# Splitting the products of the second feed-forward's output blocks into lower and upper 64 rows

## What was changed

For blocks named `w_ffn_down2`, `stream` hands over to a new function `row_tiles`. It takes a chunk (two halves, 4 k tiles) at a time. Each 128-row product becomes two products on 64 rows each, one on the array's lower and one on its upper 64 rows. In a first pass over the chunk the lower rows work for one token group and the upper rows for the other; then PE waits on a semaphore that its own last matmul counts up (`tiles_apart`), the token groups are exchanged, and a second pass over the same chunk does the other halves. The next chunk begins with the exchanged groups, without such a wait. Both halves' weights are waited for ahead of the chunk, `half_read` is counted up by 2 at its end, and the two steps of side work follow together.

```
+    def row_tiles(b):
+        v = m.acc[b.slot]
+        left_hi, left_lo = m.left[b.left]
+        groups = (0, 1)
+        for j in range(0, b.n, 2):
+            for h in (b.first + j, b.first + j + 1):
+                e.wait_ge(s["w_lo_done"], h + 1)
+            for kt in range(HALF_KT * j, HALF_KT * (j + 2)):
+                lanes.until(b.left, kt)
+                need(ready[b.left, kt])
+            for change in range(2):
+                if change:
+                    e.wait_ge(s["tiles_apart"], turn["apart"])
+                for kt in range(HALF_KT * j, HALF_KT * (j + 2)):
+                    h, i = b.first + kt // HALF_KT, kt % HALF_KT
+                    whi = m.w_hi[:, h % PART_SLOTS, i * BW:(i + 1) * BW]
+                    wlo = m.w_lo[:, h % PART_SLOTS, i * BW:(i + 1) * BW]
+                    first, last = kt == 0 and not change, kt == b.kn - 1 and bool(change)
+                    for n, (left, w) in enumerate(((left_hi, whi), (left_hi, wlo), (left_lo, whi))):
+                        for t, rows in ((groups[0], slice(0, 64)), (groups[1], slice(64, P))):
+                            mm = matmul(v[:, t, :], tile(left[:, kt, :], t)[rows], w[rows], first and n == 0, last)
+                if not change:
+                    mm.then_inc(s["tiles_apart"], 1)
+                    turn["apart"] += 1
+                    groups = groups[::-1]
+            mm.then_inc(s["half_read"], 2)
+            lanes.step()
+            lanes.step()
+
     def stream(b):
         if b.before:
             need((f"acc_freed{b.slot}", b.before))
+        if b.name == "w_ffn_down2":
+            row_tiles(b)
+            return
```

More of the change, by code:

```diff
@@ L433 @@
     *(f"x_landed{t}{j}" for t in range(2) for j in range(NB)), *(f"raw_landed{i}" for i in range(RAW_SLOTS)),
-    "w_hi_done", "w_lo_done", "half_read", "acc_freed0", "acc_freed1",
+    "w_hi_done", "w_lo_done", "half_read", "tiles_apart", "acc_freed0", "acc_freed1",
     "tile_turned", "tile_hi", "tile_lo", "row_total", "row_root", "pool_scaled",
@@ L575, in tensor_program @@
     bank_free = [None] * 4
-    turn = {"tile": 0, "task": 0, "hi": 0, "lo": 0}
+    turn = {"tile": 0, "task": 0, "hi": 0, "lo": 0, "apart": 0}
     head_ready = {}
```

## What the kernel has to compute

```
hf = rms_norm_2(x, g_ffn) @ w_ffn_in                 # 256 x 2048 by 2048 x 11264
x  = x + (silu(hf[..., :5632]) * hf[..., 5632:]) @ w_ffn_out   # 256 x 5632 by 5632 x 2048
```

## Baseline

| what | value |
|---|---|
| median of 3 runs | 2976.91 us (2976.75 to 2977.12) |
| the profiled execution | 2977.14 us, its span 2975.3 us |
| PE busy | 2955.7 us, 99% |
| weight loads (PEld) | 2464.2 us, 83% |
| DVE, ACT busy | 1643.1 us (55%), 1374.3 us (46%) |
| DMA | 187 GB/s |

### Profiler output for the unedited kernel

One profiled execution on the slowest core, in us unless ns is written; L12 is line 12 of the kernel. 1 busy time (PEld: TensorE's weight loads), 2 busy tenths in 40 slices (PEclk: granted clock), 3 DMA queues, 4 the chain that ended last, 5 costly groups with the idle time before them and its releaser, 6 DMA issues.

```text
span 2975.3 us, 33362 instructions
## 1 busy us (share of the span) xinstructions
PE 2955.7 (99%) x14022; PEld 2464.2 (83%) x14022; DVE 1643.1 (55%) x1886; ACT 1374.3 (46%) x1865; POOL 62.3 (2%) x104
## 2 busy tenths in 40 slices
PE   8999999999999999999999999999999999999999
PEld 8998778888887888888888788888888888888887
DVE  5666566556555554455555544555555555455554
ACT  5444444444554443444446555444454444344443
POOL 1000000000000000000001000000000000000000
PEclk9999999999999999999999999999999999999999
DMA  6455455555555655555555445455555555555554
GB/s 229 159 185 185 171 191 177 185 203 189 184 205 197 212 185 198 188 186 192 187 193 193 162 172 180 174 175 191 188 187 191 191 191 184 198 192 190 184 196 157
DMA packets 82805, 557.57 MB, mean 187 GB/s; under 512 B 9923, under 2 KB 10067, under 8 KB 17632
## 3 DMA queue, kind: packets, MB, share of 16 engines
q1 hardware_dynamic: 77184, 543.23, 51.6%
q0 software_dynamic: 2880, 7.91, 0.9%
q10 hardware_dynamic: 2592, 4.31, 0.5%
HBM read 553.30 MB, written 3.68 MB: 187 GB/s over the span
## 4 chain that ended last, share of the span: by engine, by line
PE 98%; DVE 1%; DMA 0%; ACT 0%; issue 0%; SPq 0%; DVEq 0%
PE acc L603 94%; PE misc L603 2%; PE misc L607 2%; DMA raw<-in_w_in 0%; DVE w_lo L1384 0%; ACT w_hi L969 0%; DVE u_lo L1390 0%; SPq L469 0%; DVE turned L1384 0%; DVE silu L1390 0%; ACT L950 0%; ACT av L953 0%; ACT mem_hi L953 0%; DVE lru_work L1384 0%; DVE drive L1384 0%
## 5 line engine op out<-in xcount | busy, mean ns | idle before, releaser
L1384 DVE TENSOR_TENSOR w_lo<-raw,w_hi 128x1024 fp32r<-128x1024 f32 x1032 | 1258.2, 1220 | 1060.2 <-ACT w_hi L969 1056.4
L969 ACT ACTIVATE w_hi<-raw 128x1024 fp32r<-128x1024 f32 x1032 | 1088.9, 1056 | 1216.6 <-PE acc L603 1207.3
L603 PE MATMUL acc<-w_hi,v_hi 128*128 128x512 f32 x1408 | 552.8, 393 | 0.0
L603 PE MATMUL acc<-w_hi,v_lo 128*128 128x512 f32 x1408 | 548.6, 390 | 0.0
L603 PE MATMUL acc<-w_lo,v_hi 128*128 128x512 f32 x1408 | 548.1, 389 | 0.0
L603 PE MATMUL acc<-w_hi,u_hi 128*128 128x512 f32 (+1 forms) x1248 | 495.3, 397 | 0.0
L603 PE MATMUL acc<-w_hi,u_lo 128*128 128x512 f32 (+1 forms) x1248 | 483.6, 388 | 0.0
L603 PE MATMUL acc<-w_lo,u_hi 128*128 128x512 f32 (+1 forms) x1248 | 482.7, 387 | 0.0
L603 PEld LDWEIGHTS acc<-w_hi,v_hi 128*128 128x128 f32 x1408 | 264.4, 188 | 55.9 <-issue 1.7
L603 PEld LDWEIGHTS acc<-w_hi,v_lo 128*128 128x128 f32 x1408 | 264.2, 188 | 55.9
L603 PEld LDWEIGHTS acc<-w_lo,v_hi 128*128 128x128 f32 x1408 | 264.5, 188 | 53.6
(11 more groups left out here) (314 smaller groups left out, 2848.0 us busy)
## 6 DMA issues: line engine op xcount, KB each, us to landing
raw<-in_w_gates SPq DMA_DIRECT2D x112, 1024.0 KB, 4.7
raw<-in_w_ffn_gate SPq DMA_DIRECT2D x88, 1024.0 KB, 4.7
raw<-in_w_ffn_up SPq DMA_DIRECT2D x88, 1024.0 KB, 4.7
raw<-in_w_ffn_down SPq DMA_DIRECT2D x88, 1024.0 KB, 4.6
raw<-in_w_in SPq DMA_DIRECT2D x68, 1024.0 KB, 4.7
raw<-in_w_out SPq DMA_DIRECT2D x32, 1024.0 KB, 4.7
raw<-in_w_branch SPq DMA_DIRECT2D x24, 1024.0 KB, 4.8
raw<-in_w_mem SPq DMA_DIRECT2D x8, 1024.0 KB, 4.7
```

The source lines that it names most:

```text
L603: return e.matmul(o, w, x, start=start, stop=stop, skip_group_check=True)
L969: e.activation(m.w_hi[:, n % PART_SLOTS, 0:HALF_KT * cols], m.raw[:, c % RAW_SLOTS, o * cols:(o + HALF_KT) * cols], ACT.Copy).then_inc(s[" ...
L1384: return e.tensor_tensor(o, a, b, op)
```

## Forecast, written ahead of the run

The prediction took PE's matmul count and spacing as the bound: 0 (pairs) + 20.7 (waits) + 1.3 (shapes) = +22.0 us on 2977.1 us, giving 2999 us. The range ran from 2980 to 3016 us and 6 us further.

## On the chip

The edit cost 0.62% of the run time.

The changed kernel takes 2994.89 us, median of 4 runs (2994.63 to 2997.16), against 2976.83 us for the kernel before in the same sessions: 18.1 us more, a ratio of 1.0062 with a 95% interval of 1.0046 to 1.0078. The forecast was 2999 us. The profiled execution took 2994.63 us, its span 2992.8 us.

What follows compares the result with a forecast made beforehand.

Steps and rivals of the forecast that it cites:

- The bound: Whole kernel: PE's matmul count and spacing set the end; every nanosecond added between two matmuls is paid in full.
- The pairs: `w_ffn_down2` products: two 64-row matmuls side by side take 227 ns, like one 128-row matmul; nothing gained or lost.
- the fixed 13.3 ns: Each PE matmul: the part of 227 ns not spent streaming columns; 14.1 us over 1056 matmuls, all splitting could remove.
- Rivals one, two and three: One, fixed 13.3 ns disappears: 2985 us, chance 0.20; two, loads bind: 3013, 0.14; three, halves not side by side: 3230, 0.09.
- The wait: Between a chunk's two passes, PE waits for its own last matmul: 0.47 us, 44 times, 20.7 us.
- That part of 4.8 us: Wait between passes: loads of the two halves taken in file; if not, the sum would be 4.8 us lower.
- the 5.9 that the prediction named as its sign: Mid-block chunk on PE: about 24 x 0.227 + 0.47 = 5.9 us, otherwise the prediction is wrong.
- the 0.36 us that the prediction itself set aside: Wait between passes: its cost per chunk if the two halves' loads would not go in file.
- The shape changes: PE switching between 128-row and 64-row instructions: 7 changes at 0.19 us, 1.3 us.
- The buffers: Two halves requested and returned at once: costed at nothing, since ACT and DVE prepare two halves during a chunk.
- The other side: Case for a lower time, rival four: fixed price goes and wait is cheap, 2973 us, chance 0.05.
- Rival four: `w_ffn_down2` blocks: fixed price goes and each wait costs only 0.19 us; 2973 us, chance 0.05.

Runs made afterwards that it cites:

- the ones with four banks: Changed kernel with its own PSUM bank for each row half and token group, no wait: by chunks 2987.25 us, by halves 2980.53 us.
- The first run with four banks: Changed kernel, chunk by chunk, with its own PSUM bank for each row half and token group, no wait: 2987.25 us.
- the run on whole rows: Kernel before, whole 128-row products, with PE waiting once a chunk for its own last matmul: 2991.26 us, ratio 1.0050.

## Afterwards

### Why the prediction was right, and where a size was off

**The bound.** Right. What was added between PE's matmuls moved the end by as much: 44 waits of 0.37 us by the chain and 7 shape changes of 0.2 make 17.8 us, measured 18.1. What was taken from PE without bringing its matmuls closer, the upper rows' products, saved 1.6 us.

**The pairs.** Right, at 227 ns. Splitting could only have taken away the fixed 13.3 ns, and the run of the lower rows alone and the ones with four banks show that it stays with each row half. Rivals one, two and three fall by the timeline: the distance is 0.227, not 0.213, 0.240 or 0.454.

**The wait.** The mechanism was right, the size was the one term off: 44 x 0.47 = 20.7 us forecast, 16.4 measured. The working had the load start 0.43 us after the last product (measured 0.44), pass in 0.11 (0.11), and then added 0.11 us because it read every row of the kernel before as loads in file. Here two loads take 0.19 us together, that is, they run side by side. That part of 4.8 us was wrong. A chunk in the middle of a block takes 5.81 us, near the 5.9 that the prediction named as its sign. The Trainium skill, page "TensorEngine Tiling (Array Packing)", section "Key Properties", has different tiles load weights in parallel, and the trace agrees: x2 in 0.19 us, twice in a row. No row of the kernel before has loads of two row halves, but a line beside the earlier trace rows speaks against loads in file wherever two parts of the array are loaded:

```profile
327.30 0.39 PE L603 MATMUL acc<-w_hi,u_lo 128*128 128x512 f32 x1
327.61 0.90 PEld L603 LDWEIGHTS misc<-probT,dv 128*64 128x64 f32 x12 [0.35 <-issue]
```

The groups by shape give the mean of these loads, 136 ns (columns as in the earlier trace rows):

```profile
L603 PEld LDWEIGHTS misc<-probT,dv 128*64 128x64 f32 x48 | 3.6, 136 | 1.4 <-issue 1.4
```

Twelve loads into two column parts take 0.90 us; in file, 0.11 us apart and 0.14 us for the last, they would take 11 x 0.11 + 0.14 = 1.35 us. So "every row of loads on PE shows them so" was a misreading: the earlier trace rows are loads into the whole array, and the four loads in the earlier trace rows go to one and the same row half (`diff` takes the halves in turn). The nearest row for two parts was the one above. With it, the wait comes to the 0.36 us that the prediction itself set aside, and the sum to 2994 us.

**The shape changes.** Right at 0.2 us. Into the first block, the timeline after reads:

```profile
2507.63 0.39 PE L603 MATMUL acc<-w_hi,v_lo 128*128 128x512 f32 x1
2507.94 0.19 PEld L603 LDWEIGHTS acc<-w_hi,f2hidden_hi 64*128 64x128 f32 x2 [0.35 <-issue]
...
2508.28 0.40 PE L603 MATMUL acc<-w_lo,f2hidden_hi 64*128 64x512 f32 x2
```

0.65 us from 2507.63 to 2508.28, where two distances are 0.45. The run without exchange and wait agrees with the sum but does not prove it: 1.3 us forecast for 7, 2.3 measured over the kernel before, with an interval from 0.6 us less to 4.8 us more than the kernel before.

**The buffers.** Right in the sum: PE's loads wait for `w_lo` for 6.6 us in 5 places, against 6.9 in 5 before. But the width of the cover had not been worked out. The first run with four banks paid for that: two more adds of DVE, 1.3 us a block, made PE wait about 1 us at six block starts.

**The other side.** Rival four needed a wait under 0.29 us and the fixed price gone; neither held.

### What to carry to other kernels

Splitting a product that already fills all 128 rows into two halves side by side bought no time on PE here: the same columns stream through each half, and the price per product stays. So the change has to earn its keep by something other than the count of products, and any wait that keeps the halves apart is paid in full where PE is the bound. A wait of PE for its own last matmul cost about 0.37 us with 512 columns; count such waits before writing them. Where other work of PE stands between that matmul and the wait, as the four transposes did in two places of the run on whole rows, the list of waits shows none; and where PSUM has room, a bank for each half and token group makes it needless. When you look for the row that prices a new overlap, take the one that has the same kind of overlap (two parts of the array), not the one that has the same kind of instruction. When work is handed back in larger pieces, look for the place where another engine's side work comes behind the same hand-back, and work out how much room it has.

### What the runs showed of the hardware that was not expected

Loads into the two row halves run side by side: two in 0.19 us, where loads into the whole array follow one another 0.11 us apart at the closest; the column parts of the window attention had shown the like. Taking 64 instead of 128 columns of weights made fp32r products of 512 columns start 0.230 us apart instead of 0.227, not closer, though a load took 0.13 us instead of 0.19. And going from 128 to 64 columns cost no shape change there: the first product with 64 columns followed the one before it at the usual distance in the timeline. The window attention's products of 64 columns carry the same `128*64` and do pay: from 327.30 to 327.61 (above) there are 0.31 us before even their first load starts, with nothing named that it waited for. What decides between the two was not tested.

```profile
2509.14 0.39 PE L603 MATMUL acc<-w_lo,v_hi 128*128 128x512 f32 x1
2509.36 0.39 PE L603 MATMUL acc<-w_hi,v_lo 128*128 128x512 f32 x1
2509.37 0.13 PEld L603 LDWEIGHTS acc<-w_hi,f2hidden_hi 128*64 128x64 f32 x1
2509.59 0.40 PE L603 MATMUL acc<-w_hi,f2hidden_hi 128*64 128x512 f32 x1
```
